# Layer 0 and layer 1 MLPs of a two-layer backbone, eight cores: MLP groups taken in pairs, with the norms around them and a first block in another order

### What does this kernel compute?

```python
def modulate(x, norm_w, shift, scale):
    return rms_norm(x, norm_w) * (1 + scale) + shift

def channel_mixer(h, w1, w2):
    return jnp.square(jax.nn.relu(h @ w1)) @ w2

for i in range(DEPTH):
    ...
    hp = modulate(xp, norm_mix[i], sh1_p, sc1_p)
    hs = modulate(xs, norm_mix[i], sh1_s, sc1_s)
    if i % 2 == 0:
        mp, ckv_new, krope_new = pool_mla_context(hp, *p0)
        ms = pool_mla_latent(hs, cache_l0_mla_ckv, cache_l0_mla_krope, *p0)
    else:
        mp, k_new, v_new = na_context(hp, w_in_l1, na_q_norm_l1, na_k_norm_l1, w_out_l1)
        ms = na_latent(hs, cache_l1_na_k, cache_l1_na_v, w_in_l1, ..., rel_bias_l1, w_out_l1)
    xp = xp + g1_p * mp
    xs = xs + g1_s * ms
    xp = xp + g2_p * channel_mixer(modulate(xp, norm_mlp[i], sh2_p, sc2_p), mlp1[i], mlp2[i])
    xs = xs + g2_s * channel_mixer(modulate(xs, norm_mlp[i], sh2_s, sc2_s), mlp1[i], mlp2[i])
```

### Which lines change?

The two MLPs take their groups in pairs `p`: up(p) goes through the segments and makes both groups' tiles for each, down(p) follows at once and sums both groups' 8 matmuls into one tile, so DVE adds half as many tiles to the residual. The weights stand in the new order of use: m1.0, m1.1, m2.0, m2.1, m1.2 and so on. DVE's scale steps of the norms ahead of the MLPs are written between the residual adds of later segments, two per tile; the last two norms of each go into the first eight tiles of up(0). The c norms are written between the adds of the last down, and ACT shifts a block before it squares the next. The last head's reciprocals go from DVE to ACT, as Ln and then Exp of the negative. The first block's four products go channel by channel, in the order in which `h` comes. The load of qk.1 is issued later.

```diff
+        def up_at(layer, g, si, j):
+            return ((g // 2 * len(segs[layer]) + si) * 2 + g % 2) * 4 + j
...
-        W_ORDER = [w % g for g in range(8) for w in ("m1.0.%d", "m2.0.%d")]
+        W_ORDER = [w % g for p in range(4) for w in ("m1.0.%d", "m2.0.%d") for g in (2 * p, 2 * p + 1)]
...
+            def first_mm():
...
+                eng.wait_ge(wkv_in.sem, wkv_in.at())
+                eng.wait_ge(wq_in.sem, wq_in.at())
...
+                for k, c in enumerate(N_ORDER):
+                    h_done(eng, name, c)
+                    for j in range(2):
+                        t = mm(PB[1 + j], wkv[:, c, j * 128:(j + 1) * 128], h[:, c, :], k == 0, k == 7)
...
+                    for j in range(2):
+                        t = mm(PB[z_bank(("q", 0, j))][:, 0:NB[0]], wq[:, c, j * 128:(j + 1) * 128], h[:, c, 0:NB[0]], k == 0, k == 7)
...
                 def down(p):
+                    w2 = []
+                    for g in (2 * p, 2 * p + 1):
+                        w2n = "m2.%d.%d" % (layer, g)
+                        w2.append(wview(w2n, 4, 1024))
+                        eng.wait_ge(w_sig(w2n).sem, w_sig(w2n).at(w2n))
                     for si in range(ns):
-                        eng.wait_ge(asq.sem, asq.at(layer, (g * ns + si) * 4 + 3))
+                        eng.wait_ge(asq.sem, asq.at(layer, up_at(layer, 2 * p + 1, si, 3)))
...
-                            for j in range(4):
-                                t = mm(PB[4 + i % 4][:, 0:n], w2[:, j, m * 128:(m + 1) * 128], ag[g % 2][:, j, si * 512:si * 512 + n], j == 0, j == 3)
+                            for k in range(8):
+                                t = mm(PB[4 + i % 4][:, 0:n], w2[k // 4][:, k % 4, m * 128:(m + 1) * 128],
+                                       ag[k // 4][:, k % 4, si * 512:si * 512 + n], k == 0, k == 7)
...
-                        if layer == 0 and g == 7 and si:
-                            norm("c%d" % (si - 1))
-
-                up(0)
-                for g in range(1, 8):
-                    up(g)
-                    down(g - 1)
-                down(7)
+                            if layer == 0 and p == 3 and si and m == 4:
+                                norm("c%d" % (si - 1))
+
+                for p in range(4):
+                    up(p)
+                    down(p)
...
-                eng.reciprocal(out=rden[v, 0:n], in_=raw[qb][o, 0:n]).then_inc(rec.sem, rec.up(h, qb))
-                eng.wait_ge(rec.sem, rec.at(h, qb))
+                if h < 7:
+                    eng.reciprocal(out=rden[v, 0:n], in_=raw[qb][o, 0:n]).then_inc(rec.sem, rec.up(h, qb))
+                    eng.wait_ge(rec.sem, rec.at(h, qb))
+                else:
+                    eng.wait_ge(rec7.sem, rec7.at(qb))
...
+                                if g < 2 and si == 0 and j < 3:
+                                    norm("m%d.%d" % (layer, ns - 2 + g), N_ORDER[3 * j:3 * j + 3])
...
+                            if layer == 0 and p == 3 and si and m >= 6:
+                                norm_c("c%d" % (si - 1), C_DVE[2 * m - 12])
+                                norm_c("c%d" % (si - 1), C_DVE[2 * m - 11])
...
-                if tb:
-                    norm("m0.%d" % (tb - 1))
+                    if tb >= 2 and m < 4:
+                        norm("m0.%d" % (tb - 2), N_ORDER[2 * m:2 * m + 2])
...
+                                if g < 2 and si == 0 and j:
+                                    norm_add("m%d.%d" % (layer, ns - 2 + g), A_ADD[2 * j - 2:2 * j])
...
+            for qb in range(4):
+                eng.wait_ge(raw_ev.sem, raw_ev.at(7, qb))
+                eng.wait_ge(nrm.sem, nrm.at(7, qb - 1) if qb else nrm.at(6, 3))
+                act(rden[64:128, 0:NB[qb]], raw[qb][0:64, 0:NB[qb]], AF.Ln).then_inc(rec7_ln.sem, rec7_ln.up(qb))
+                eng.wait_ge(rec7_ln.sem, rec7_ln.at(qb))
+                act(rden[64:128, 0:NB[qb]], rden[64:128, 0:NB[qb]], AF.Exp, scale=-1.0).then_inc(rec7.sem, rec7.up(qb))
```

More of the change, by code:

```diff
@@ L1051, in down @@
-                def down(g):
-                    w2n = "m2.%d.%d" % (layer, g)
-                    w2 = wview(w2n, 4, 1024)
-                    eng.wait_ge(w_sig(w2n).sem, w_sig(w2n).at(w2n))
+                        for g in (2 * p, 2 * p + 1):
+                            w1n = "m1.%d.%d" % (layer, g)
+                            w1 = wview(w1n, 8, 512)
+                            if si == 0:
+                                eng.wait_ge(w_sig(w1n).sem, w_sig(w1n).at(w1n))
+                            if g == 1 and si == 0:
+                                norm("m%d.%d" % (layer, ns - 1))
+                            if g == 0:
+                                h_ready(eng, "m%d.%d" % (layer, si))
+                            for j in range(4):
+                                i = up_at(layer, g, si, j)
+                                if i >= 4:
+                                    eng.wait_ge(relu.sem, relu.at(layer, i - 4))
+                                elif layer:
+                                    eng.wait_ge(l_oe.sem, l_oe.at(2, 4 + i))
+                                elif i == 3:
+                                    eng.wait_ge(out_ev.sem, out_ev.at(3, 4))
+                                n = segs[layer][si][1]
+                                for c in range(8):
+                                    t = mm(PB[i % 4][:, 0:n], w1[:, c, j * 128:(j + 1) * 128], hv[:, c, si * 512:si * 512 + n], c == 0, c == 7)
+                                t.then_inc(m1.sem, m1.up(layer, i))
@@ L1552, in down @@
                             t.then_inc(m2_ev.sem, m2_ev.up(layer, i))
-                            if layer == 0 and g == 7 and si >= 2 and m >= 4:
-                                norm_c("c%d" % (si - 2), C_DVE[m - 4])
-                up(0)
-                for g in range(1, 8):
-                    up(g)
-                    down(g - 1)
-                down(7)
+                            if layer == 0 and p == 3 and si and m >= 6:
+                                norm_c("c%d" % (si - 1), C_DVE[2 * m - 12])
+                                norm_c("c%d" % (si - 1), C_DVE[2 * m - 11])
+                for p in range(4):
+                    up(p)
+                    down(p)
             eng.wait_ge(c_pool.sem, c_pool.at("ident"))
@@ L1737, in vector @@
                     t.then_inc(l_oe.sem, l_oe.up(qi, m))
-                if qi:
-                    norm("m1.%d" % (qi - 1))
+                    if qi == 2 and m < 4:
+                        norm("m1.0", N_ORDER[2 * m:2 * m + 2])
             mlp(1)
@@ L2196, in weight_done, with mlp_up, mlp_down, mlp_rest @@
                     eng.wait_ge(l_o.sem, l_o.at(2, 7))
-            def mlp(layer, lo, hi):
-                for g in range(lo, hi):
+            def mlp_up(layer, p):
+                for g in (2 * p, 2 * p + 1):
                     weight("m1.%d.%d" % (layer, g), d_mlp1[layer][:, g * 512:(g + 1) * 512].rearrange("(c p) n -> p c n", p=128))
+            def mlp_down(layer, p):
+                for g in (2 * p, 2 * p + 1):
                     weight("m2.%d.%d" % (layer, g), d_mlp2[layer][g * 512:(g + 1) * 512, :].rearrange("(j p) n -> p j n", p=128))
+            def mlp_rest(layer):
+                mlp_down(layer, 0)
+                for p in range(1, 4):
+                    mlp_up(layer, p)
+                    mlp_down(layer, p)
             eng.memset(ident_f, 1.0).then_inc(c_pool.sem, c_pool.up("one"))
```

151 lines of the change are left out of this document (69 added, 82 removed).

### What did one profiled run look like?

One profiled execution on the slowest core, in us unless ns is written; L12 is line 12 of the kernel. 1 busy time (PEld: TensorE's weight loads), 2 busy tenths in 40 slices (PEclk: granted clock), 3 DMA queues, 4 the chain that ended last, 5 costly groups with the idle time before them and its releaser, 6 DMA issues.

```text
span 2210.0 us, 31522 instructions; the slowest of 8 cores (2187.6 to 2210.0 us)
## 1 busy us (share of the span) xinstructions
PE 1965.0 (89%) x9138; PEld 863.5 (39%) x9138; DVE 1324.9 (60%) x1903; ACT 1119.6 (51%) x1510; POOL 443.0 (20%) x406
## 2 busy tenths in 40 slices
PE   3887778999999997889999999699989797999998
PEld 1333323333333333334444444344444333444443
DVE  2575655545546535636666668477776746556656
ACT  1676666777777992431111114578788844121120
POOL 3334333423314201410000005400000004000000
PEclk8897789999999999989999999799999969999999
DMA  9625141857568142042222225422213340342233
GB/s 183 154 82 138 30 81 33 129 86 108 96 91 131 32 148 39 1 58 39 39 39 39 39 39 143 68 59 53 58 39 68 55 136 1 57 77 39 39 58 115
DMA packets 112049, 161.18 MB, mean 73 GB/s; under 512 B 14224, under 2 KB 74576, under 8 KB 110608
## 3 DMA queue, kind: packets, MB, share of 16 engines
q0 software_dynamic: 73904, 74.78, 24.8%
q1 hardware_dynamic: 37984, 84.39, 13.1%
HBM read 216.58 MB, written 17.33 MB: 106 GB/s over the span
## 4 chain that ended last, share of the span: by engine, by line
PE 73%; DVE 9%; issue 7%; ACT 6%; DMA 3%; POOL 1%; DVEq 0%; ACTq 0%; POOLq 0%; SPq 0%
PE psum L722 73%; DVE x L1327 2%; DMA w<-w_ada 2%; DVE tmp_m L1327 1%; DMA w<-w_mlp 1%; ACT E L1747 1%; DVE tmp L1327 1%; DVE PL L1330 1%; ACT h L1748 1%; DVE KTL L1327 1%; DVE w L1519 1%; ACT sstat L1747 1%; ACT rden L1747 0%; DVE attn L1330 0%; DVE ssk L1387 0%
## 5 line engine op out<-in xcount | busy, mean ns | idle before, releaser
L722 PE MATMUL psum<-h_mlp,w 128*128 128x512 bf16 (+1 forms) x2240 | 508.6, 382 | 28.7 <-DMA w<-w_mlp 14.4
L1747 ACT ACTIVATE PT<-psum 128x1024 bf16<-128x1024 f32 (+1 forms) x440 | 424.1, 988 | 121.0 <-PE psum L722 118.0
L1747 ACT ACTIVATE relu<-psum 128x512 f32<-128x512 f32 (+1 forms) x224 | 131.5, 588 | 536.8 <-PE psum L722 527.0
L722 PE MATMUL psum<-act,w 128*128 128x512 bf16 (+1 forms) x1792 | 382.7, 375 | 0.2 <-DVE xT L1327 0.2
L722 PEld LDWEIGHTS psum<-h_mlp,w 128*128 128x128 bf16 x2240 | 220.3, 99 | 289.6 <-issue 51.7
L1330 DVE TENSOR_TENSOR act<-relu 128x512 bf16<-128x512 f32 (+1 forms) x224 | 152.4, 682 | 244.9 <-ACT relu L1747 244.9
L722 PE MATMUL psum<-QT,KT 96*128 96x512 bf16 (+2 forms) x896 | 257.2, 370 | 28.4 <-issue 14.3
L722 PE MATMUL psum<-PT,Vh 128*128 128x512 bf16 (+2 forms) x896 | 256.4, 368 | 0.6 <-ACT PT L1747 0.6
L722 PEld LDWEIGHTS psum<-act,w 128*128 128x128 bf16 x1792 | 175.1, 98 | 205.2 <-issue 0.6
L1327 DVE SCALAR_TENSOR_TENSOR xT<-psum,mods,xT 128x512 f32<-128x512 f32 (+1 forms) x288 | 208.7, 732 | 46.8 <-PE psum L722 24.2
L1327 DVE SCALAR_TENSOR_TENSOR x<-psum,mods,x 128x512 f32<-128x512 f32 x216 | 160.2, 749 | 38.1 <-PE psum L722 18.9
(11 more groups left out here) (164 smaller groups left out, 2269.1 us busy)
## 6 DMA issues: line engine op xcount, KB each, us to landing
w<-w_mlp POOLq DMA_DIRECT2D x32, 1024.0 KB, 13.3
w<-w_ada POOLq DMA_DIRECT2D x24, 1024.0 KB, 12.3
x_stage<-xall SPq DMA_DIRECT2D x9, 2048.0 KB, 11.2
T<-rbt SPq DMA_DIRECT2D x16, 512.0 KB, 3.6
RA<-scr_k SPq DMA_DIRECT2D x40, 192.0 KB, 4.7
xT<-xall SPq DMA_DIRECT2D x3, 2048.0 KB, 16.8
x<-scr_x SPq DMA_DIRECT2D x3, 2048.0 KB, 26.1
RB<-scr_k SPq DMA_DIRECT2D x40, 128.0 KB, 4.9
```

Source lines behind the costliest of these rows:

```text
L722: return eng.matmul(out, lhsT=lhsT, rhs=rhs, start=start, stop=stop)
L1747: return eng.activation(out=out, in_=in_, func=func, scale=scale)
```

### How long did it take before?

| | |
|---|---|
| runs, us | 2212.92 median, 2212.43 lowest, 2304.09 highest, of 3 |
| profiled execution, us | 2211.59, its slowest core's span 2210.0 (core 5) |
| spans of the eight cores, us | 2187.6 (core 3) to 2210.0 |
| busy in the span | PE 1965.0 us (89%), DVE 1324.9 (60%), ACT 1119.6 (51%), POOL 443.0 (20%) |
| chain that ended last | PE 73%, DVE 9%, issue 7%, ACT 6%, DMA 3%, POOL 1% |
| mean granted TensorE clock | 0.944 to 0.951 of full speed |

### What was expected?

Matmuls bind the steady MLP, so only edges could move. Terms sum to 62.4 us on core 5 (span 2147.6); core 2, gaining 52.7, is slowest at 2149.2, and offsets of 1.6 and 1.3 give 2152, range 2134 to 2170.

### Did it help?

Faster: a run takes 2.8% less time than it did.

The changed kernel takes 2151.24 us, against 2212.68 before (medians of four executions each); the ratio is 0.9724, 95% interval 0.9702 to 0.9746. The forecast was 2152, in a range from 2134 to 2170. The profiled execution has a span of 2148.8 us on core 6, the slowest; core 5, whose rows stand ahead of the prediction, went from 2210.0 to 2144.8. Most kernels had executions in which the cores of a die were granted a lower clock; the ratios, and the times in the table of experiments, leave those out.

A forecast was written before the change was run, and what follows sets the result against it.

The forecast's parts named there:

- end of the attention: Layer 0, before the output projection: reciprocals on ScalarE start TensorE 2.5 us earlier and remove a 4.32 wait and restart; 8.5 us.
- residual adds, layer 0 and 1: Output projections: scale steps spread between adds remove waits of 3.27 and 4.06 us, then 3.27, with restarts; 10.8 and 5.0.
- late weight, layer 0 and 1: MLP starts: m1.1 loaded in time removes weight waits of 10.45 and 3.95 us and their slow restarts; 13.2 and 5.7.
- start of up(0), layer 0 and 1: MLP starts: old waits of 4.3 and 9.7 us go, 2.5 and 3.0 come back; net 1.8 and 6.7.
- layer 0 to layer 1: After layer 0's last product: c norms fit into segments, first key sums come some 10 us later; gain about 9 us.
- first block: Kernel start: TensorE starts with the weights instead of waiting for the last h; gain 1.7 us, between 0 and 2.5.
- What bounds the kernel: MLP middle: matmuls bind, TensorE busy 200.00 of 200 us; pairing and VectorE's relief are worth nothing there, only edges move.
- The two norms jam up(0): Rival, start of up(0): VectorE's steps and POOL's squares slow each other, 13.4 us less gain, 2165; chance 0.15.
- The store sets the hand-over: Rival, layer 0 to layer 1: the store of the values sets the time, 9 us less gain, 2161; chance 0.12.
- The bound of 13.7: Layer 0 to layer 1: upper bound of the gain if all three waits, 2.47, 6.47 and 4.73 us, go.
- The m2 pair late: Rival, layer 1's MLP: the m2 weight pair lands late, up to 4 us and a restart, 2158; chance 0.06.
- the pairs starve TensorE: Rival, both MLPs: down waits for both m2 at 14 turns; losing 53 us and 44 more needs 7 us each; chance 0.03.

The follow-up runs named there:

- recip_vector: The changed kernel with the last head's reciprocals back on VectorE, the new order of the four copies kept; 2168.8 us.
- steps_in_rows: The changed kernel with the scale steps of m0.0, m0.1 and m1.0 in rows of eight again, behind a segment's last add; 2167.5 us.
- before_use_order: The kernel before with only its MLP weights put in the order of use for single groups, groups still one at a time; 2201.9 us.
- the last kernel: The changed kernel with a second buffer for new values and their first two blocks emptied ahead of VectorE's c3 steps; 2138.2 us.
- hand_over_again: The changed kernel with a second values buffer, two value blocks emptied before c3's steps, and c0 to c2 steps one tile earlier; 2142.0 us.
- m2_held_back: The changed kernel with GpSimd held ahead of layer 0's first m2 load until 28 of up(0)'s 32 tiles are made; 2167.4 us.

### Why was the prediction right, point by point?

| term | forecast, core 5 | measured | by |
|---|---|---|---|
| end of the attention | 8.5 | 8.7 | recip_vector, 2.42 + 6.24, median core |
| residual adds, layer 0 and 1 | 10.8 and 5.0 | 11.6 and 5.1 | steps_in_rows, median core |
| late weight, layer 0 and 1 | 13.2 and 5.7 | 13.3 and 6.8 | before_use_order, core 5 |
| start of up(0), layer 0 and 1 | 1.8 and 6.7 | 2.6 and 7.0 | what is left of A and E, core 5 |
| layer 0 to layer 1 | 9 | 9.2 | core 5: 9.51 of C and 1.07 of D, less 1.36 in B |
| first block | 1.7 | 1.75 | core 5: 82.70 to 80.95 |

The row on the start of up(0) is a remainder: A fell by 33.72 on core 5, of which 6.24, 11.6 and 13.3 are shown; E by 18.94, of which 5.1 and 6.8. The span of core 5 fell by 65.2 where the sum said 62.4. The prediction foresaw the slowest core afterwards at 2149.2; it was 2148.8, though core 6 and not core 2 (2147.8). That the first block fits is luck: on core 5 it gained 1.75, in the median of the eight cores 0.5 (82.64 to 82.12), and the run made for it does not show its size.

*What bounds the kernel* held: the middle is full, and VectorE's relief is worth nothing there, with groups one by one or in pairs.

*End of the attention.* TensorE's wait fell from 5.84 to 3.65, that is by 2.2 where the sum has 2.5, and a segment takes 2.23 us instead of 2.45. The output projection starts at 839.61, and 839.5 was the forecast, but that is chance: 839.5 left out the first block's gain, and core 5 lost 1.5 us again between the second block's sums and the end of the attention (753.5 to 755.0 us), within what differs from run to run. The first Ln starts at 837.33, as soon as the first copy is there, so nothing was added ahead of it and the sum by the rows, 8.5 and not 5.8, was the right one. The Trainium skill ("ScalarE: Activation LUTs", section "Table sets: the hidden batching unit") has both functions in one set, and the trace agrees.

*The two norms jam up(0)* fell: 0.81 us in layer 0 and 0.39 + 1.06 in layer 1, less than the 2.5 and 3.0 charged. But that is owed to the pairs, which the prediction did not say: with groups one by one, layer 1 waits 4.72 and 3.87. That "taking groups in pairs is worth nothing there" is true of the middle, but two other terms, the start of layer 1's up(0) and the hand-over to layer 1, have the pairs as their condition.

*Layer 0 to layer 1.* The size was right, and the reason, a chain that fits a segment of 13.8 + 1.7 us, names the pairs. The runs show the shares: pairs alone 5.0 of the 8.2 in B + C, the placement 3.2 on top.

*The store sets the hand-over* was half true. It did not hold back the first key sums (8.95, forecast 10), so the 9 stayed; it did hold the next stretch, and 7.3 us went with a second buffer. The bound of 13.7, all three waits gone, holds for the change alone: with the last kernel's edits on top, B + C + D came out 20.4 us shorter than before (418.44 against 438.87).

*The m2 pair late* and *the pairs starve TensorE* fell: in layer 0 the pair landed 14 us ahead of its use on core 5, and holding it back 25 us cost 12.6; in layer 1 no core waited either.

*Steps and GpSimd.* The prediction took 0.95 us a step for one mild price. It is no mild price but a mean over steps that waited for GpSimd and steps that did not; the row of eight from the earlier trace rows step by step (ns, min/median/max):

```profile
L1327 DVE SCALAR_TENSOR_TENSOR tmp_m<-xT,mods,rs_m x8: 739/868/1523, 881.1 to 888.0; 128x512 f32<-128x512 f32 x8
```

The last four took 0.74 each, the first four 1.00, 1.52, 1.52 and 1.17. The first three met GpSimd's squares, and each ended 0.55 us after the square it met; the last section has the rule behind it. The sum did not suffer, since the steps' mean was right.

*Not tested.* The later load of qk.1 has no run of its own.

### What carries over to other kernels?

Read the gain of a rearrangement at the edges, one wait and its restart at a time; terms added that way came out within some 1 us each, the first block's by luck. One edit can be the condition of another: the c steps between the last adds paid 3.2 us with the groups in pairs, where a segment of the last `down` is twice as long, and cost 6.1 without. And after a wait has gone, look at what the engine behind it does next: here a copy that waited for a store stood ahead of work that TensorE needs, and cost 7.3 us, more than twice what the placing of the c norms gave there. Last, a wait is put down in a row to one engine, and the kernel may wait for another: the products after the last `down` wait for the last add.

### What did the runs show of the hardware?

A scale step of VectorE, which has two inputs from SBUF, waits until a scale step or square of GpSimd (a TENSOR_TENSOR) that is under way is done. One meeting in the changed kernel, core 5, each engine's row for a step of c0:

```profile
1308.49 1.45 POOL L2123 TENSOR_TENSOR tmp_m<-xT,rs_m 128x512 f32<-128x512 f32 x1 [2.44 <-ACT h_mlp L1773]
```

```profile
1309.06 1.43 DVE L1350 SCALAR_TENSOR_TENSOR tmp_m<-xT,mods,rs_m 128x512 f32<-128x512 f32 x1 [0.25 <-ACT h_mlp L1773]
```

GpSimd's ends at 1309.94, VectorE's 0.55 us later. All 17 scale steps of the c norms, in the changed kernel and in hand_over_again on core 5, that started at least 0.2 us before such a GpSimd step ended, ended 0.55 us after it; four with no GpSimd step beside them took 0.74. So the price is what is left of GpSimd's step: up to 1.76 us for a step in hand_over_again, where all twelve met one. GpSimd's own steps go from 1.27 to as much as 1.72 us. The Trainium skill ("SBUF — State Buffer", section "Who interferes with whom") says that such an instruction and a GpSimd one that reads SBUF contend, and that what they contend for is an exclusive lock; for these instructions the trace agrees. GpSimd's shifts (TENSOR_SCALAR) also read SBUF, but beside them it does not show: the last step in the row of eight of the earlier trace rows, from 888.03 to 888.77, took 0.74 us inside a shift that lasted from 887.61 to 890.12.

A 1 MB weight load lands after 11.4 us when it is issued by itself, and after 10.9 and 15.7 when two are issued 0.8 us apart; of four within 6 us (core 1 of m2_held_back) the last two took 25.7 and 26.5. In the changed kernel all are short of the 56 us that up(0) lasts (900.02 to 956.17), so what counts there is when the load is issued.
